# Rotated queries and keys projected first, their rotation moved between the other projections, and the first attention unit ahead of the last norm

**Profiler page.** One profiled execution on the slowest core, in us unless ns is written; L12 is line 12 of the kernel. 1 busy time (PEld: TensorE's weight loads), 2 busy tenths in 40 slices (PEclk: granted clock), 3 DMA queues, 4 the chain that ended last, 5 costly groups with the idle time before them and its releaser, 6 DMA issues.

```text
span 2845.8 us, 57676 instructions
## 1 busy us (share of the span) xinstructions
PE 2501.9 (88%) x23118; PEld 1496.3 (53%) x23118; DVE 771.8 (27%) x1878; ACT 557.6 (20%) x1074; POOL 349.0 (12%) x392
## 2 busy tenths in 40 slices
PE   5978888989968999999869787889799599999996
PEld 3557767547553444444445666775475444444443
DVE  1255544126231100000123655441261400000011
ACT  3221112246130000000032111113470300000000
POOL 0011110007000111111000111100170001111110
PEclk8977889988978999999989789899899699999998
DMA  6102110410506999999751011213105179999995
GB/s 266 53 27 87 61 61 33 126 49 2 207 37 234 398 401 400 399 396 396 264 197 60 31 61 69 83 31 98 48 2 207 49 303 396 396 393 402 401 400 209
DMA packets 95160, 550.17 MB, mean 193 GB/s; under 512 B 12576, under 2 KB 21344, under 8 KB 35200
## 3 DMA queue, kind: packets, MB, share of 16 engines
q1 hardware_dynamic: 80352, 516.06, 45.8%
q0 software_dynamic: 14624, 31.60, 4.6%
HBM read 518.87 MB, written 28.74 MB: 192 GB/s over the span
## 4 chain that ended last, share of the span: by engine, by line
PE 69%; issue 15%; DVE 10%; DMA 2%; POOL 2%; ACT 1%; DVEq 0%; SPq 0%; POOLq 0%; ACTq 0%
PE psum L1147 24%; PE psum L1154 12%; PE psum L781 6%; PE psum L1094 5%; PE psum L896 2%; PE psum L878 2%; PE psum L898 2%; PE psum L861 1%; PE psum L739 1%; PE psum L1135 1%; POOL arena L497 1%; PE psum L1071 1%; PE psum L862 1%; PE psum L1107 1%; PE psum L1060 1%
## 5 line engine op out<-in xcount | busy, mean ns | idle before, releaser
L1147 PE MATMUL psum<-arena,mixT 128*64 128x512 f32 x3072 | 677.7, 597 | 3.7 <-DVE mixT L1526 1.7
L1147 PEld LDWEIGHTS psum<-arena,mixT 128*64 128x64 f32 x3072 | 218.4, 138 | 414.3 <-issue 413.2
L1154 PE MATMUL psum<-arena,mixT 128*32 128x256 f32 x6144 | 344.8, 380 | 0.0
L1154 PEld LDWEIGHTS psum<-arena,mixT 128*32 128x32 f32 x6144 | 193.1, 110 | 172.8 <-issue 51.9
L1534 DVE TENSOR_TENSOR hT<-hT,psum 128x512 f32<-128x512 f32 x32 | 22.0, 687 | 731.6 <-PE psum L1147 731.6
L996 PE MATMUL psum<-hT,stream 128*128 128x512 f32 (+1 forms) x640 | 180.8, 442 | 10.2 <-DMA stream<-in_w_in 10.2
L477 POOL TENSOR_TENSOR arena<-arena,cst 128x256 f32<-128x256 f32 x100 | 81.3, 820 | 761.5 <-PE psum L878 407.7
L781 PE MATMUL psum<-hT,stream 128*128 128x128 f32 (+1 forms) x576 | 162.0, 442 | 4.0 <-ACT hT L584 4.0
L532 POOL DMA_INDIRECT acc_rows<-hT x32 | 50.1, 1565 | 892.3 <-ACT hT L712 864.0
L996 PEld LDWEIGHTS psum<-hT,stream 128*128 128x128 f32 x640 | 99.7, 194 | 90.4 <-issue 87.0
L1094 PE MATMUL psum<-mixT,stream 128*128 128x128 f32 (+1 forms) x512 | 140.6, 435 | 0.0
(11 more groups left out here) (284 smaller groups left out, 3003.2 us busy)
## 6 DMA issues: line engine op xcount, KB each, us to landing
arena<-in_w_gate SPq DMA_DIRECT2D x128, 1024.0 KB, 8.2
arena<-in_w_up SPq DMA_DIRECT2D x128, 1024.0 KB, 14.3
arena<-in_w_down SPq DMA_DIRECT2D x128, 1024.0 KB, 15.5
stream<-in_ada_w SPq DMA_DIRECT2D x32, 1024.0 KB, 5.1
stream<-in_w_in SPq DMA_DIRECT2D x24, 1024.0 KB, 5.0
arena<-in_ada_w SPq DMA_DIRECT2D x16, 1024.0 KB, 9.5
stream<-in_w_out SPq DMA_DIRECT2D x8, 1024.0 KB, 5.5
acc_rows<-mixT POOLq DMA_DIRECT2D x10, 512.0 KB, 7.4
```

What stands on the lines that cost most here:

```text
L1147: last = mm(out[HD * half:HD * half + HD, :], lhs(k), ring[:, first + k // 2, k % 2, 512 * half:512 * half + 512], start=k == 0, stop=k == ...
L1154: last = mm(out[TC * quarter:TC * quarter + TC, :], lhs(k), ring[:, first + k // 2, k % 2, 256 * quarter:256 * quarter + 256], start=k == ...
```

**Starting point.**

- time, median of 3 runs: 2846.64 us (2846.49 to 2849.37)
- time of the profiled execution: 2847.48 us
- its span: 2845.8 us
- TensorE matmul busy: 2501.9 us (88%)
- VectorE busy: 771.8 us (27%)
- ScalarE busy: 557.6 us (20%)
- GpSimd busy: 349.0 us (12%)
- chain that ended last: PE 69%, issue 15%, DVE 10%, DMA 2%, POOL 2%, ACT 1%

**Computes.**

```python
h = rms_norm(x, p['norm1_g']) * (1.0 + sc1) + sh1
qa, ka, va, u_rw, qc, kc, vc = project(h, p)              # h @ w_in, heads, norms of q and k
oa = neighbourhood_attention(qa, ka, va, k_na, v_na, p['na_rpb'])
ob, _ = rwkv_mix(u_rw, jnp.transpose(s_rw, (1, 0, 2, 3, 4)), p)
oc = window_attention(axial_rope(qc), axial_rope(kc), vc, k_swa, v_swa, p['swa_sink'])
return finish(x, oa, ob, oc, g1, sh2, sc2, g2, p)          # out projection, router, experts
```

**Change tried.** The projections now come in the order `qc` (three chunks), `kc`, `qa` (three), `ka` (three), with the weight pieces loaded in that order; the chunks' pairs of banks are shifted so that chunk 9 has banks 4 and 5. The rotation product of chunk `i` is issued in the middle of projection `i + 4`, into bank 6, and VectorE combines it after the multiply of chunk `i + 2`. The head sums of chunks 3 to 6 wait until that rotation has been read. TensorE issues the scores of attention unit 0 before the head sums of chunk 9, VectorE makes its logits before the multiply of chunk 8, and ScalarE takes its exponentials between the norms of chunks 8 and 9. Since the norm's scratch is still in use then, the odd units up to 7 put their logits into `mixT`, and even units into two tiles of their own.

```diff
-                order = [5, 6, 0, 1, 2, 3, 4]
+                order = [5, 6, 3, 4, 0, 1, 2]
...
-        swap = carve(at, 516)[:, 0:LAT]
-        free = [nrm[:, 0, 0:516], nrm[:, 1, 0:516], arena[:, at[0] - 516:at[0]], carve(at, 516)]
-        Ssb = [free[0:2], free[2:4]]
+        swap = mixT[:, 7, 0:LAT]
+        s_even, s_odd = [carve(at, 516) for _ in range(2)], [nrm[:, a, 0:516] for a in range(2)]
+        s_early = [mixT[:, 5 + a, 0:516] for a in range(2)]
+
+        def logits(n):
+            return s_even if n % 2 == 0 else s_early if n < EARLY else s_odd
...
+        def qk_bank(c):
+            return bank(2 * ((c + 2) % 3), 2)
...
@@ ScalarE @@
+                for c in range(8):
+                    qk_square(c)
+                    qk_scale(c)
+                qk_square(8)
+                qk_square(9)
+                qk_scale(8)
+                exp(0)
+                qk_scale(9)
...
                 for n in range(len(ATT) + 3):
-                    if n < len(ATT):
+                    if 1 <= n < len(ATT):
                         exp(n)
...
@@ TensorE @@
+                def rotation(i):
+                    pe.wait_ge(sem["qk_used"], l * INCS["qk_used"] + i + 1)
+                    pe.wait_ge(sem["qk_ms"], l * INCS["qk_ms"] + i + 3)
+                    dst = kc if i == 3 else qc[:, i, :]
+                    mm(bank(6), C("rot"), dst[:, 0:LAT], start=True, stop=True).then_inc(sem["rope_mm"], 1)
...
+                                if 4 <= c < 8 and lo == 0 and k == KD // 2:
+                                    rotation(c - 4)
                         last.then_inc(sem["qk_done"], 1)
                         if c >= 1:
+                            if 4 <= c < 8:
+                                pe.wait_ge(sem["roped"], l * INCS["roped"] + c - 3)
                             qk_norm(c - 1)
                         c += 1
-                qk_norm(9)
-                pe.wait_ge(sem["qk_used"], l * INCS["qk_used"] + 10)
-                for i in range(4):
-                    dst = kc if i == 3 else qc[:, i, :]
-                    mm(bank(i), C("rot"), dst[:, 0:LAT], start=True, stop=True).then_inc(sem["rope_mm"], 1)
-
-                pe.wait_ge(sem["roped"], l * INCS["roped"] + 4)
...
+                    if n in (0, 4, 8):
+                        pe.wait_ge(sem["qk_used"], l * INCS["qk_used"] + 8 + n // 4)
...
                     if n_ < len(ATT):
                         scores(n_)
+                    if n_ == 0:
+                        qk_norm(9)
+                    if n_ == 3:
+                        pe.wait_ge(sem["qk_used"], l * INCS["qk_used"] + 9)
+                    if n_ == 4:
+                        pe.wait_ge(sem["qk_used"], l * INCS["qk_used"] + 10)
...
@@ VectorE @@
-                for i in range(4):
+
+                def rotated(i):
                     dst = kc if i == 3 else qc[:, i, :]
                     dve.wait_ge(sem["rope_mm"], l * INCS["rope_mm"] + i + 1)
-                    v(V.tensor_tensor(swap, bank(i), C("sin"), ALU.mult))
+                    v(V.tensor_tensor(swap, bank(6), C("sin"), ALU.mult))
                     v(V.tensor_tensor(dst[:, 0:LAT], dst[:, 0:LAT], C("cos"), ALU.mult))
                     out("roped", V.tensor_tensor(dst[:, 0:LAT], dst[:, 0:LAT], swap, ALU.add))
+
+                for c in range(8):
+                    normalized(c)
+                    if 2 <= c < 6:
+                        rotated(c - 2)
...
                 for n in range(len(ATT) + 4):
                     if n < len(ATT):
                         negated(n)
+                    if n < 2:
+                        normalized(8 + n)
                     if 1 <= n <= len(ATT):
                         inverse_sum(n - 1)
```

More of the change, by code:

```diff
@@ L123 @@
 RW_DD = LEVELS + 3
+EARLY = 8
 N_ATT = 3 * 4 + 3 * 4 + 3 + 3
@@ L661, in _, with qk_square @@
                 act.wait_ge(sem["out_state"], l * INCS["out_state"] + 16)
-                for c in range(10):
+                def qk_square(c):
                     act.wait_ge(sem["qk_done"], l * INCS["qk_done"] + c + 1)
@@ L665, in _, with qk_scale @@
                         act.wait_ge(sem["qk_used"], l * INCS["qk_used"] + c - 1)
-                    A(nrm[:, c % 2, :], bank(2 * (c % 3), 2)[:, 0:TOK], ACT.Square).then_inc(sem["nsq"], 1)
+                    A(nrm[:, c % 2, :], qk_bank(c)[:, 0:TOK], ACT.Square).then_inc(sem["nsq"], 1)
+                def qk_scale(c):
                     act.wait_ge(sem["qk_norm"], l * INCS["qk_norm"] + c + 1)
@@ L677, in exp @@
                             act.wait_ge(sem["att_t"], l * INCS["att_t"] + n - 3)
-                        A(Pb[:, n % 4, a, 0:w], Ssb[n % 2][a][:, 0:w], ACT.Exp, scale=-1.0, bias=stats[:, n % 4, a, 0:1],
+                        A(Pb[:, n % 4, a, 0:w], logits(n)[a][:, 0:w], ACT.Exp, scale=-1.0, bias=stats[:, n % 4, a, 0:1],
                           accum_out=stats[:, n % 4, a, 1:2]).then_inc(sem["att_p"], 1)
+                for c in range(8):
[6 more added lines that the diff above has]
+                qk_scale(9)
                 def pt(n):
@@ L991, in _ @@
                             pe.wait_ge(sem["rw_final"], l * INCS["rw_final"] + 1)
-                        elif c == 1:
+                        elif c == 2:
                             pe.wait_ge(sem["v_done"], l * INCS["v_done"] + 10)
@@ L995, in _ @@
                             for k in range(KD):
-                                last = mm(bank(2 * (c % 3), 2)[:, lo:hi], stream[:, s, k, j * P:(j + 1) * P], hT[:, k, lo:hi],
+                                last = mm(qk_bank(c)[:, lo:hi], stream[:, s, k, j * P:(j + 1) * P], hT[:, k, lo:hi],
                                           start=k == 0, stop=k == KD - 1)
@@ L1401, in _, with normalized @@
                 values_in(4, 2 * NT)
-                for c in range(10):
-                    x = bank(2 * (c % 3), 2)
+                def normalized(c):
+                    x = qk_bank(c)
                     r = nrm[:, c % 2, :]
                     dve.wait_ge(sem["nsr"], l * INCS["nsr"] + c + 1)
-                    g = naq8 if c < 3 else PV("na_k") if c < 6 else swq8 if c < 9 else PV("sw_k")
-                    if c < 3:
-                        v(V.tensor_scalar(r, r, g, None, ALU.mult))
+                    if 4 <= c < 7:
+                        v(V.tensor_scalar(r, r, naq8, None, ALU.mult))
@@ L1409, in _ @@
                         for j in range(4):
                             view = lambda t: t[:, 0:LAT].rearrange("p (r j c) -> p r j c", r=8, j=4)[:, :, j, :]
-                            v(V.tensor_tensor(qa[:, c, P * j:P * j + P].rearrange("p (r c) -> p r c", r=8)[:, :, :],
+                            v(V.tensor_tensor(qa[:, c - 4, P * j:P * j + P].rearrange("p (r c) -> p r c", r=8)[:, :, :],
                                               view(x), view(r), ALU.mult))
-                        out("qk_used", V.tensor_tensor(qa[:, c, LAT:TOK], x[:, LAT:TOK], r[:, LAT:TOK], ALU.mult))
+                        out("qk_used", V.tensor_tensor(qa[:, c - 4, LAT:TOK], x[:, LAT:TOK], r[:, LAT:TOK], ALU.mult))
@@ L1414, in _ @@
                     else:
-                        dst = ka[:, c - 3, :] if c < 6 else qc[:, c - 6, :] if c < 9 else kc
+                        dst, g = (qc[:, c, :], swq8) if c < 3 else (kc, PV("sw_k")) if c == 3 else (ka[:, c - 7, :], PV("na_k"))
                         out("qk_used", V.scalar_tensor_tensor(dst, x[:, 0:TOK], g, r, ALU.mult, ALU.mult))
-                        if c < 6 or c == 9:
+                        if c >= 3:
                             out("k_ctx", V.tensor_copy(small[:, 61:62], ident[:, 0:1]))
-                for i in range(4):
+                def rotated(i):
@@ L1441, in negated @@
                         if kind in ("sw", "csw"):
-                            V.tensor_copy(Ssb[n % 2][a][:, w:w + 1], neg_sink[:, h:h + 1])
+                            V.tensor_copy(logits(n)[a][:, w:w + 1], neg_sink[:, h:h + 1])
                         else:
                             V.tensor_copy(stats[:, n % 4, a, 3:4], ident[:, 0:1])
-                        V.tensor_tensor_reduce(Ssb[n % 2][a][:, 0:w], bank(a)[:, 0:w], add[:, 0:w], -1.0,
+                        V.tensor_tensor_reduce(logits(n)[a][:, 0:w], bank(a)[:, 0:w], add[:, 0:w], -1.0,
                                                neg_sink[:, h:h + 1] if kind in ("sw", "csw") else -NEG, ALU.add, ALU.min,
```

**Effect.** Run time went down by 0.9%.

| | before | after |
|---|---|---|
| time, median of 5 runs | 2846.49 us (2843.3 to 2849.37) | 2820.38 us (2815.03 to 2821.88) |
| ratio, 95% interval | | 0.991 (0.9897 to 0.9924) |
| span of the profiled execution | 2845.8 us | 2819.8 us |

A forecast was written before the change was run, and what follows sets the result against it. At the attention's start it saw TensorE waiting on short ScalarE and VectorE chains: 17.5 us less there, 3.5 us more in the projections, net 14 us a layer, 28 us in two. Forecast 2819 us, between 2810 and 2830.

The forecast's parts named there:

- The rotations leave the chain, and unit 0 uses the wait for the last norm: Start of each layer's attention: rotations are done while projections run, unit 0 fills the last norm's wait; together 17.5 us less.
- Unit 2 about 11.5 us after the head sums: Start of attention: ScalarE's last two norms, their multiplies and unit 0's exponentials remain, so unit 2 begins 17.5 us sooner.
- The four rotation products cost 3.5 us in the projections: Projections, limited by TensorE: 512 columns in two passes take about 0.9 us per rotation product, 3.5 us for four.
- All of it reaches the end: After the attention: what follows, expert weights included, starts from its end, so net 14 us a layer, 28 us in two.
- The strongest way to the other side: Attention: earlier, sparser start holds TensorE's lower clock longer; 0.8 us on some 25 units, 20 us a layer, about 2858 us.

**Why the prediction was right, and what it left out.**

The main cause of the 26 us is that the serial chain between the last projection of queries and keys and the steady run of the attention became shorter: its four rotations, 11.1 us in the trace before, are now done while other chunks are projected, and the first of the attention's 30 units fills the wait for the last norm. From the end of the last projection to the first product of the output projection a layer took 105.1 us before and 88.1 us after, 17.1 us less, against 1.8 to 3.4 us more in the projections.

**The rotations leave the chain, and unit 0 uses the wait for the last norm: right, and the rotations are most of it.** With the rotations moved alone and unit 0's logits and exponentials left behind the last norm, that stretch took 91.7 us, 13.5 us below the kernel before. With unit 0 ahead alone and the rotations back on the chain it took 102.1 and 103.4 us, 3.1 and 1.8 us below. The two parts nearly add up to the 17.1 us. The 13.5 us hold more than the rotations: in that run unit 0's scores, 1.9 us of the chain before, also run while the last norm is under way, and the last norm's multiply ends 0.9 us earlier, as the last chunk is squared ahead of the norm of the one before.

**Unit 2 about 11.5 us after the head sums (TensorE's sums for the norm) of chunk 8, the last but one, instead of 29.0 us: right.** It was 10.7 us. ScalarE goes through it without a pause, as the prediction counted: two norms with four table loads of 1.28 us, with unit 0's exponentials between them. In detail the sum is off: its terms add up to 11.7 us, not 11.5 us, and one of them, 1 us for the multiply of chunk 8, is not on the chain, since VectorE does it while ScalarE takes the exponentials. Measured were 3.8 us for norm 8, 1.3 us for the exponentials, 4.2 us for norm 9 and 1.4 us for VectorE's multiply and inverse sum.

**The four rotation products cost 3.5 us in the projections: right.** They cost 0.85 us each, 3.4 us in all. Layer 1's projections grew by that, layer 0's by 1.8 us, as its waits for weights fell out shorter.

**All of it reaches the end: nearly.** Unit 2 came 18.3 us earlier, the output projection 17.1 us, so 1.2 us a layer were given back. The step that the prediction lacks is the pace of what follows. The first twelve units, the neighbourhood attention's, are paced by GpSimd, which needs 1.41 us for a unit's bias and 1.6 us for its normalization. With the bias cut to 8 of 256 columns for units 2 to 11, units 7 to 11 came every 2.46 us instead of 2.94 us, and the stretch was 1.6 to 1.9 us shorter. The end follows neither the first logits nor GpSimd's first operation: with the latter moved 4.2 us earlier and unit 2's logits 2.0 us later, the stretch grew by 0.5 to 0.6 us. It follows GpSimd's normalization of unit 2, from which on GpSimd works almost without a gap wherever it has its full work; whether this operation counts or another one of the same unbroken run, they don't tell. In layer 0 that operation started 34.5 us after the last projection before and 17.7 us after the change, 16.8 us less; from it to the output projection it took 70.7 and 70.4 us, and between 70.3 and 70.7 us in both layers of every other kernel that left GpSimd its work, but for one layer with 71.7 us (unit 0 ahead alone), in whose last 4.6 us TensorE's granted clock was 0.52.

**The strongest way to the other side, a lower clock of TensorE through more of the attention for about 2858 us: it went the other way.** (The two rows it names are 0.52 us apart; its 0.8 us a unit come out only with a unit's second score products, 0.64 us against 0.39 us.) In the kernel before TensorE's granted clock was 0.63 of full from the head sums to the first scores and 0.50, its level of 1.2 GHz, through units 0 to 4. In the changed kernel the first three units ran at 2.4 GHz, and only the 11.3 us after them had a mean of 0.55. Unread products put into the pauses held 2.4 GHz in both kernels: the kernel before got 4.0 us a layer from it (105.1 to 101.1 us), the changed one nothing (88.1 and 88.0 us). So about 4 of the 17.1 us are time that the lower clock had cost in the long pause, and 13.1 us are the shorter chain at equal clock. The prediction had these 4 us inside its 29.0 us without naming them. They are no third part beside the rotations and unit 0: how they divide between those two, no run shows. The Trainium skill, "TensorE: Matmul & The Clock Gate", Part 1, says that the gate follows how busy the engine has recently been; the filled pauses agree, with 1.00 instead of 0.50.

**The range.** The forecast was 2819 us, 28 us less in all; the two layers gained 29.1 us between their projections and their output projections, and 3 us of scatter elsewhere took the measured difference to 26 us. That 2820.4 us lies so near is in part luck: unit 2's earlier start (0.8 us a layer), GpSimd's pace (1.2 us a layer), layer 0's cheaper projections (1.7 us) and the scatter (3 us) moved the time in different directions.

**What to carry to other kernels.**

Work that a serial tail on another engine holds, and that needs only early results, can be taken off the tail by producing its inputs first; price it on the engine that it then shares, here 0.85 us of TensorE for each 2.2 us of VectorE. When a stretch is made to start earlier, look for the engine that works without a gap inside it: what counted here was how much earlier that engine's unbroken run began. A long pause of the matmul engine can cost twice, itself and the lower clock in it and after it (here 21 us and 4.0 us a layer), unless another engine is behind by then, as in the changed kernel.

**What the runs showed of the hardware.**

Each norm loads ScalarE's tables twice, once for Ln and once for Exp, 1.28 us each, and the activation starts within 0.02 us of the load's end. The Trainium skill, "ScalarE: Activation LUTs", section "What ACT_TABLE_LOAD costs", gives 1283 ns for the load, which agrees, and a drain of about 1380 ns beside it, which these rows don't show: unit 0's exponentials end at 628.04 us, the load begins at 628.06 us, and the Ln at 629.35 us. The Trainium skill, "ScalarE: Activation LUTs", section "Table sets: the hidden batching unit", says that Ln followed by Exp needs one load, as one set holds both; here there are two. Putting both in one set wasn't tried, so what it would save isn't shown. On the chain that is left, 10.7 us to unit 2, the four loads are 4.9 us.
